# Split products in passes of 264, 256 and 260 columns, and the first gated convolution shared out anew

**Profiler page.** The page is one execution under the profiler, slowest core; times in us unless marked ns, Lnnn a source line. Parts: engine busy times, 40 slices in busy tenths (PEclk is TensorE's granted clock), DMA queues, the critical chain, the costliest instruction groups (busy, mean ns, idle before and its releaser), DMA issues. The chain is left out here.

```text
span 472.7 us, 9736 instructions; the slowest of 8 cores (470.3 to 472.7 us)
## 1 busy us (share of the span) xinstructions
PE 462.7 (98%) x3932; PEld 454.6 (96%) x3932; DVE 302.1 (64%) x652; ACT 195.4 (41%) x402; POOL 127.9 (27%) x160
## 2 busy tenths in 40 slices
PE   8899999999999999999999999989999999999997
PEld 8799999999999999999999999878899999999997
DVE  3876998669999999999834324673015655654000
ACT  5867757544544444444645235645242010010000
POOL 1424201224444444444011020223023323321000
PEclk9999999999999999999999999998999999999999
DMA  8999545545655555555555554541578999999920
GB/s 212 323 346 333 183 144 191 184 151 187 190 185 181 178 180 182 181 187 177 197 186 185 179 179 155 172 165 46 168 196 244 293 291 292 298 286 307 296 82 17
DMA packets 28268, 96.03 MB, mean 203 GB/s; under 512 B 3136, under 2 KB 5056, under 8 KB 28224
## 3 DMA queue, kind: packets, MB, share of 16 engines
q1 hardware_dynamic: 27936, 95.12, 64.3%
q10 hardware_dynamic: 288, 0.30, 0.3%
HBM read 94.87 MB, written 0.54 MB: 202 GB/s over the span
## 5 line engine op out<-in xcount | busy, mean ns | idle before, releaser
L1279 PE MATMUL banks<-h_hi,w_hi 128*128 128x260 f32 x512 | 147.0, 287 | 2.3 <-DVE w_lo L851 2.1
L1280 PE MATMUL banks<-h_lo,w_hi 128*128 128x260 f32 x512 | 144.5, 282 | 0.0
L1281 PE MATMUL banks<-h_hi,w_lo 128*128 128x260 f32 x512 | 144.5, 282 | 0.0
L851 DVE TENSOR_TENSOR w_lo<-w_raw,w_hi 128x1024 fp32r<-128x1024 f32 (+1 forms) x95 | 115.9, 1241 | 21.6 <-ACT w_hi L549 21.6
L488 POOL TENSOR_SCALAR tb<-zb,par 128x260 f32<-128x260 f32 (+1 forms) x88 | 83.6, 950 | 120.5 <-DVE zb L1061 116.6
L1279 PEld LDWEIGHTS banks<-h_hi,w_hi 128*128 128x128 f32 x512 | 96.3, 188 | 3.3 <-DVE w_lo L851 2.7
L1284 PE MATMUL banks<-hq,w_raw 128*128 128x131 f32 (+1 forms) x832 | 96.9, 277 | 0.0
L1280 PEld LDWEIGHTS banks<-h_lo,w_hi 128*128 128x128 f32 x512 | 96.4, 188 | 0.0
L1281 PEld LDWEIGHTS banks<-h_hi,w_lo 128*128 128x128 f32 x512 | 96.3, 188 | 0.0
L1284 PEld LDWEIGHTS banks<-hq,w_raw 128*128 128x128 f32 x832 | 94.2, 190 | 0.7
L549 ACT ACTIVATE w_hi<-w_raw 128x1024 fp32r<-128x1024 f32 (+1 forms) x95 | 92.1, 1015 | 3.9 <-DMA w_raw<-w_stream 3.8
(11 more groups left out here) (158 smaller groups left out, 494.2 us busy)
## 6 DMA issues: line engine op xcount, KB each, us to landing
w_raw<-w_stream SPq DMA_DIRECT2D x175, 512.0 KB, 3.8
par<-x_t SPq DMA_DIRECT2D x3, 260.0 KB, 10.2
out_t<-par SPq DMA_DIRECT2D x8, 65.5 KB, 3.0
ws<-w_s SPq DMA_DIRECT2D x1, 512.0 KB, 17.4
bs<-b_s SPq DMA_DIRECT2D x1, 512.0 KB, 18.0
w_raw<-w_stream SPq DMA_DIRECT2D x2, 128.0 KB, 3.6
w_raw<-w_stream SPq DMA_DIRECT2D x1, 256.0 KB, 4.7
par<-conv SPq DMA_DIRECT2D x1, 240.0 KB, 17.7
```

The costliest lines, as they stand in the source:

```text
L851: nc.vector.tensor_tensor(w_lo[:, s, part], w_raw[:, s, part], w_hi[:, s, part].bitcast(F32), ALU.subtract).then_inc(lower_dve, 1)
L1279: nc.tensor.matmul(to, hi, m_hi, start=first, stop=False)
L1280: nc.tensor.matmul(to, hi, m_lo, start=False, stop=False)
L1281: mm = nc.tensor.matmul(to, lo, m_hi, start=False, stop=last)
```

**Starting point.**

| | before |
|---|---|
| time, median of 3 runs | 473.48 us (472.76 to 474.51) |
| profiled execution: span of the slowest core | 472.7 us |
| spans of the 8 cores | 470.3 to 472.7 us |
| TensorE busy | 462.7 us (98%), 3932 passes |
| VectorE busy | 302.1 us (64%) |
| ScalarE busy | 195.4 us (41%) |
| GpSimd busy | 127.9 us (27%) |
| granted TensorE clock, mean of a core | 0.996 to 1.000 |

**Computes.**

```python
def conv_ffn(x, g_norm, w_in, conv_w, conv_b, w_out):
    h = rms_norm(x, g_norm)
    hu = causal_depthwise_conv(h @ w_in, conv_w, conv_b)      # width 3
    gate, up = jnp.split(hu, 2, axis=-1)
    return (jax.nn.silu(gate) * up) @ w_out

def chunked_sgu(x, g_norm, w_in, g_v, w_s, b_s, w_out):
    h = rms_norm(x, g_norm)
    z = jax.nn.gelu(h @ w_in, approximate=False)
    u, v = jnp.split(z, 2, axis=-1)
    ...
    return y.reshape(b, s, SGU_WIDTH) @ w_out

def reference(x, ...):                       # D_MODEL 1024, D_FF 2816, all float32
    x = x + chunked_sgu(x, ...)
    x = x + conv_ffn(x, ...)
    k_band, v_band = shared_kv(x, ...)
    x = x + swa_sink_attention(x, k_band, v_band, ...)
    x = x + conv_ffn(x, ...)
    return x
```

**Change tried.** The upper and lower halves of an activation now lie side by side in one tensor, `h_hi | h_lo`. The first pass multiplies `w_hi` by the last 4 columns of the upper half and all 260 of the lower half, 264 columns, into bank columns 0 to 263. The second multiplies `w_hi` by the first 256 columns of the upper half, into columns 4 to 259. The third multiplies `w_lo` by the 260 columns of the upper half, into columns 4 to 263. So the last 4 columns of the result lie in two places, 0 to 3 and 260 to 263, and are added after the bank has been read: by GpSimd (`add_tail`) in the mixer and the first up-projection, by VectorE elsewhere. With 258 columns, in the down-projection, the passes have 260, 256 and 258. In the first feed-forward ScalarE makes the first tap, GpSimd the product and its lower half.

```diff
@@ TensorE @@
                     if split_index(c) is not None:
-                        nc.tensor.matmul(to, hi, m_hi, start=first, stop=False)
-                        nc.tensor.matmul(to, hi, m_lo, start=False, stop=False)
-                        mm = nc.tensor.matmul(to, lo, m_hi, start=False, stop=last)
+                        tail = width - MAIN
+                        nc.tensor.matmul(bank[:, 0:width + tail], hi, moving[:, MAIN:], start=first, stop=False)
+                        nc.tensor.matmul(bank[:, tail:width], hi, moving[:, 0:MAIN], start=False, stop=False)
+                        mm = nc.tensor.matmul(bank[:, tail:width + tail], lo, moving[:, 0:width], start=False,
+                                              stop=last)
@@ layout; MAIN = 256, TAIL = 4, WIDE = 264 @@
-        h_hi = sb("h_hi", [P, KT, W], F32R)
-        h_lo = sb("h_lo", [P, KT, W], F32R)
+        h = sb("h", [P, KT, 2 * W], F32R)
+        h_hi, h_lo = h[:, :, 0:W], h[:, :, W:]
@@ GpSimd @@
+            def add_tail(j, g, slot):
+
+                pool.wait_ge(group_free, g + 1)
+                nc.gpsimd.tensor_tensor(zb[:, slot, 2 + WIDE - TAIL:2 + WIDE], zb[:, slot, 2 + WIDE - TAIL:2 + WIDE],
+                                        zb[:, slot, 2:2 + TAIL], ALU.add).then_inc(tail_added, 1)
...
-            taps(0, FU0, W)
+            for j in range(2 * FT + 4):
+                if j < 2 * FT:
+                    add_tail(2 * KT + j, FU0 + j, j % 3)
+                if j >= 3 and j % 2 == 1:
+                    n = (j - 3) // 2
+                    if n:
+                        pool.wait_ge(c_hi_done, n)
+                        nc.gpsimd.tensor_tensor(c_lo[:, n - 1, :], ab[:, (n - 1) % 2, F0:W],
+                                                c_hi[:, n - 1, :].bitcast(F32), ALU.subtract).then_inc(c_ready, 1)
+                    if n < FT:
+                        pool.wait_ge(taps_done, 2 * (n + 1))
+                        pool.wait_ge(silu_done, n + 1)
+                        nc.gpsimd.tensor_tensor(ab[:, n % 2, :], sbuf[:, n % 2, :], tb[:, (2 * n + 1) % 4, :],
+                                                ALU.mult).then_inc(prod_done, 1)
@@ ScalarE @@
+                def first_tap(j):
+                    f = j // 2 + FT * (j % 2)
+                    c = COL_CONV + f
+                    act.wait_ge(tail_added, 2 * KT + j + 1)
+                    if j >= 4:
+                        act.wait_ge(prod_done, j // 2 - 1)
+                    nc.scalar.activation(tb[:, j % 4, :], zb[:, j % 3, TAIL + 2:TAIL + 2 + W], ACT.Identity,
+                                         bias=par[:, c + 3 * 2 * FT:c + 3 * 2 * FT + 1],
+                                         scale=par[:, c + 2 * 2 * FT:c + 2 * 2 * FT + 1]).then_inc(tap_first, 1)
@@ VectorE, after the mixer's output and the down-projection @@
+                    if width > MAIN:
+                        first = width - MAIN
+                        tail = slice(cols.stop - first, cols.stop)
+                        link(nc.vector.tensor_tensor(xT[:, dt, tail], banks[:, bank_of(g), 0:first], xT[:, dt, tail],
+                                                     ALU.add))
```

More of the change, by code:

```diff
@@ L36 @@
 SHIFT = 3
+MAIN = 2 * P
+TAIL = W - MAIN
+WIDE = W + TAIL
 V0 = 0
@@ L160, in early_goal @@
     return goals[j] if j < len(goals) else split_goal(V0 + j)
+Z0 = (TAIL, 0)
 def first_column(g):
@@ L251, in build @@
         ones_tail = sb("ones_tail", [P, 2], F32)
-        r_bc = sb("r_bc", [P, W], F32)
+        r_bc = sb("r_bc", [P, WIDE], F32)
         acc = sb("acc", [P, 3 * P], F32)
@@ L258, in build @@
         work_at = plan[0]
-        zb = sb("zb", [P, 3, W + 4], F32)
+        zb = sb("zb", [P, 3, WIDE + 4], F32)
         tb = sb("tb", [P, 4, W], F32)
@@ L263, in build @@
         after_work = plan[0]
-        q_hi = sb("q_hi", [P, PAIRS, P], F32R, work_at + 3200)
+        q_hi = sb("q_hi", [P, PAIRS, P], F32R, work_at + 3232)
         q_lo = sb("q_lo", [P, PAIRS, P], F32R)
         big = max(plan[0], after_work)
[L269 to L272, removed]
+        y = sb("y", [P, KT, 2 * W], F32R, big)
+        y_hi, y_lo = y[:, :, 0:W], y[:, :, W:]
+        u_sb = sb("u_sb", [P, KT, 2 * W], F32, big)[:, :, W:]
         v_tok = sb("v_tok", [P, 2, D], F32)
@@ L280, in build @@
         bs = sb("bs", [P, KT, P], F32)
-        c_hi = sb("c_hi", [P, FT, W], F32R, big)
-        c_lo = sb("c_lo", [P, FT, W], F32R)
+        c = sb("c", [P, FT, 2 * (W - F0)], F32R, big)
+        c_hi, c_lo = c[:, :, 0:W - F0], c[:, :, W - F0:]
         c_sb = sb("c_sb", [P, FT, W2], F32, big)
@@ L287, in build @@
         kx = sb("kx", [P, 2, W], F32)
-        kr = sb("kr", [P, 2, W], F32)
+        kr = sb("kr", [P, 2, WIDE], F32)
         ksq = sb("ksq", [P, 2, 3 * P], F32)
         q_roots = sb("q_roots", [P, 3, NH + 1], F32)
-        vr = sb("vr", [P, 2, W], F32)
+        vr = sb("vr", [P, 2, WIDE], F32)
         vk_tok = sb("vk_tok", [P, 3, 2 * P], F32)
@@ L338, in build @@
         sums_read = sem("sums_read")
+        tail_added = sem("tail_added")
         gelu_done = sem("gelu_done")
@@ L363, in build @@
         bias_done = sem("bias_done")
+        key_added = sem("key_added")
+        value_added = sem("value_added")
         ksq_done = sem("ksq_done")
@@ L461, in _ @@
             add_squares(0, W)
-            add_squares(1, W)
+            def add_tail(j, g, slot):
+                pool.wait_ge(group_free, g + 1)
+                nc.gpsimd.tensor_tensor(zb[:, slot, 2 + WIDE - TAIL:2 + WIDE], zb[:, slot, 2 + WIDE - TAIL:2 + WIDE],
+                                        zb[:, slot, 2:2 + TAIL], ALU.add).then_inc(tail_added, 1)
+            for j in range(2):
+                add_tail(j, V0 + j, j % 3)
+            for k in range(1, KT):
+                if k + 1 < KT:
+                    add_tail(k + 1, V0 + k + 1, (k + 1) % 3)
+                pool.wait_ge(sq_done, KT + k + 1)
+                if k > 1:
+                    pool.wait_ge(sq_added, 7 + k - 1)
+                nc.gpsimd.tensor_tensor(acc[:, 0:W], acc[:, 0:W], sqb[:, k % 2, 0:W], ALU.add).then_inc(sq_added, 1)
             pool.wait_ge(ws_landed, 16)
@@ L470, in _ @@
                                     channel_multiplier=0).then_inc(w_last_masked, 1)
+            for j in range(KT, KT + 5):
+                add_tail(j, V0 + j, j % 3)
             pool.wait_ge(last_mixed, 1)
             for g in range(KT):
+                if g >= 2 and g % 2 == 0:
+                    j = KT + 4 + g // 2
+                    add_tail(j, V0 + j, j % 3)
                 if g >= 2:
@@ L535, in _ @@
             add_squares(4, W1)
-            taps(1, GU0, W2)
+            pool.wait_ge(conv_landed, 16)
+            for j in range(2 * FT):
+                f = j // 2 + FT * (j % 2)
+                c = COL_CONV + 4 * 2 * FT + f
+                p = FT + j // 2
+                pool.wait_ge(group_free, GU0 + j + 1)
+                pool.wait_ge(prod_done, p - 1)
+                nc.gpsimd.tensor_scalar(tb[:, j % 4, 0:W2], zb[:, j % 3, 2:2 + W2],
+                                        par[:, c + 2 * 2 * FT:c + 2 * 2 * FT + 1],
+                                        par[:, c + 3 * 2 * FT:c + 3 * 2 * FT + 1],
+                                        ALU.mult, ALU.add).then_inc(tap_first, 1)
         @block.scalar
@@ L570, in keep_factors @@
                 act.wait_ge(r_full, n + 1)
-                nc.scalar.activation(r_bc[:, q0:W], banks[:, 7, 0:W - q0], ACT.Copy).then_inc(r_done, 1)
+                if q0 == 0:
+                    nc.scalar.activation(r_bc[:, 0:TAIL], banks[:, 7, MAIN:W], ACT.Copy)
+                nc.scalar.activation(r_bc[:, TAIL + q0:], banks[:, 7, 0:W - q0], ACT.Copy).then_inc(r_done, 1)
             every, late = slice(0, W), slice(Q0, W)
@@ L605, in _ @@
                 split_to(early_goal((8, 8, 9, 9, 10), j))
-                act.wait_ge(group_free, V0 + j + 1)
+                act.wait_ge(tail_added, j + 1)
                 if j >= 4:
                     act.wait_ge(vt_full, j - 3)
-                nc.scalar.activation(v_last[:, j, :], zb[:, j % 3, 2 + 2 * P:2 + W], ACT.Gelu).then_inc(v_last_done, 1)
-                nc.scalar.activation(tb[:, j % 4, :], zb[:, j % 3, 2:2 + W], ACT.Gelu).then_inc(gelu_done, 1)
+                nc.scalar.activation(v_last[:, j, :], zb[:, j % 3, 2 + WIDE - TAIL:2 + WIDE],
+                                     ACT.Gelu).then_inc(v_last_done, 1)
+                nc.scalar.activation(tb[:, j % 4, :], zb[:, j % 3, 2 + TAIL:2 + WIDE], ACT.Gelu).then_inc(gelu_done, 1)
                 if j == 0:
@@ L628, in _ @@
                     keep_tokens(KT - 4 + j)
-                act.wait_ge(group_free, U0 + j + 1)
-                nc.scalar.activation(u_sb[:, j, :], zb[:, (KT + j) % 3, 2:2 + W], ACT.Gelu).then_inc(gelu_done, 1)
+                act.wait_ge(tail_added, KT + j + 1)
+                nc.scalar.activation(u_sb[:, j, :], zb[:, (KT + j) % 3, 2 + TAIL:2 + WIDE], ACT.Gelu).then_inc(gelu_done, 1)
```

(73 more changed lines are left out.)

21 lines of the change are left out of this document (8 added, 13 removed).

**Outcome.** Change in run time: +0.8%.

The kernel became slower: the ratio to the kernel before is 1.008, 95% interval 1.0054 to 1.0106, which is 3.8 us. Its two undisturbed executions took 477.29 and 477.87 us, against 472.76 to 474.51 us before; two others, 490.2 and 490.5 us, had cores at a clock of 0.93 to 0.94 and are left out of the ratio. On single cores the change is smaller.

The account below looks back on a forecast made before the run. TensorE was taken as the limit where the change acts. From 473.5 us, 5.6 us for shorter 256-column passes came off and 1.1 us was added, giving 469.0 us, range 465.0 to 475.0.

Parts of the forecast that it names:

- a pass of exactly 256 columns would be 9.5 ns shorter: In each split tile, the one pass of exactly 256 columns was estimated at 109.5 ns, 9.5 ns less, once a tile.
- a further step in a pass: In TensorE's split passes, columns beyond 256 were assumed, without a row showing it, to add an extra cost.
- 590 tiles times 9.5 ns, 5.6 us: Gain counted on 590 of 752 tiles (7.1 us for all), given start-up, transfers and a near-full VectorE in the mixer.
- the 112 ns of the native passes: Native products of 131 columns, 802 passes in 90 us, the shortest of three pass kinds compared with split widths.
- tail additions at the turns, "some 1 us in all": At the turns between products, the tail additions were to cost some 1 us in all, entered as 1.1 us.
- No columns saved: In a split tile, passes of 264 + 256 + 260 columns equal 3 x 260, so TensorE has no fewer columns.
- TensorE the limit of the up-projection: In the first up-projection TensorE is busy throughout, 56.00 us with 469 passes; relieving VectorE alone buys nothing.
- The rival that I named, 476 us: The 11 ns belong to every split pass, nothing returns, turns lengthen: 476 us; slower by over 0.5% had 0.12.
- VectorE to be relieved in the up-projection: VectorE, full at 40.00 of 40.00 us, loses product and lower half (0.41 and 0.42 us once in two groups).

**Why the prediction was wrong.**

The prediction was 469.0 us with 465 to 475 us, faster at 0.58; measured were 477.29 and 477.87 us, 0.8% slower.

**The step that failed: a pass of exactly 256 columns would be 9.5 ns shorter.** I took it that columns beyond 256 open a further step in a pass, and counted 590 tiles times 9.5 ns, 5.6 us. There is no such step. With one width in each group of the down-projection, the distance between the starts of two split passes was 120.2 ns at 260 columns, 120.0 at 256, 113.5 at 240, 111.5 at 224, 111.3 at 192 and 110.8 at 128. So a pass of 256 columns costs what one of 260 does, and 264 + 256 + 260 are 3 x 260. Inside the new kernel's tiles, the distance behind a pass of 256 columns was 118.2 ns in the up-projection, 1.8 ns less than the 120.0 ns of before and not 9.5, and its neighbours took that back (122.0 ns behind 264 columns, 121.3 behind 260): a tile took 361.5 ns instead of 360.1, and in the down-projection 358.2 instead of 358.8. So the gain was nil, and the gain was the only reason for forecasting faster.

The rows could not show a step. I had read 119.4 and 118.7 ns for passes of 260 and 258 columns from counts in windows, which take in two passes from before the window; from start to start it was 120.0 and 119.6 ns. Both widths lie above 256, so a fixed part in every pass and a step beyond 256 columns look alike in them. And the 112 ns of the native passes, which I took as a sign of a pass without the extra step, is nearly the floor of 111 ns that the narrow split passes reach: it says nothing of a step at 256. The Trainium skill, in "TensorE: Matmul & The Clock Gate", section "LDWEIGHTS (loading the stationary operand)", gives a weight load as columns over 1.2, which for 128 columns is an estimate of 107 ns. By that rule, a floor just above it would be the weight load's, and the measured 111 ns agrees; no run here changed the weights' width, so the cause of the floor is not shown. The same page of the Trainium skill, in "Back-to-back issue gap", has 262 cycles for 256 columns as the gap of a matmul by itself, 109 ns; the split pass, with a weight load each, measured 120.0 ns, and the measurement decides.

**The term that was too small: tail additions at the turns, "some 1 us in all".** This is the main cause of the measured loss. With the new passes kept and the tail additions left out, the ratio to before fell from 1.008 to 1.002, so they cost about 0.6%, 2.8 us (0.3 to 0.9% by the two intervals). In the stretches: TensorE reached the mixer's output product at 66.0 us instead of 64.8 (24 cores with, 40 without them in the mixer), and 1.1 us of that is its wait for the token tiles that ScalarE copies out of PSUM, which grew from 0.9 to 2.0 us. The stretch from the down-projection to the end of the values took 44.2 us and 43.7 without the additions, and the turn to the attention's output product 5.4 us and not 5.0 on cores whose clock stayed whole. I had priced the operation, not its place. On VectorE it is 0.16 to 0.31 us long, and on GpSimd 0.20 us at its shortest. But one that fell into a weight split of VectorE took 1.12 us, another stood behind two mask operations of GpSimd, 2.66 us together, and ScalarE's gelu waited for each, with the token tiles behind it.

**What held.** No columns saved; TensorE the limit of the up-projection, so that moving VectorE's work alone buys nothing: with three passes of 260 columns and only the work moved, the ratio was 0.9997 (0.9983 to 1.001). The rival that I named, 476 us, had the right sign and mechanism: nothing comes back from the passes, and the tail additions with a late GpSimd lengthen the turns. I gave slower by over 0.5% a chance of only 0.12.

**What missed without cost.** I expected VectorE to be relieved in the up-projection. It stayed at 39.77 of 40.00 us, since its taps took 604 instead of 531 ns in the mean once the product and its lower half ran on GpSimd, and 684 ns with only the work moved. TensorE did not wait for it, so nothing came of it.

**What stays open.** The passes themselves lengthen the mixer's output product and up-projection by 0.6 us, in every kernel with the new passes and in none without, tail additions or not. It is the 1.4 ns a tile named above; why the neighbours of the pass of 256 columns take more than it gives is not shown. On cores whose clock stayed whole, the stretches up to the attention's output product add up to 2.9 us, and what lies behind was 0.4 us shorter, which leaves 2.5 of the 3.8. With the new passes and additions alone, the cores at a clock of 1.000 took 472.8 us in the mean (14 of them) against 470.0 (63 of them) for the kernel before, measured beside it, 2.8 us, and the slowest core's time rose by 2.9 us. So most of the loss is there without any lowered clock, and what the whole change showed beyond it rests on two executions.

In the attention the clock of some cores falls for a while, in the profiles of all kernels: on 2 of 8 cores before, 5 after, 5 with the passes and additions alone, but 4 with the work moved alone. There the output product of the attention took 21.0 to 22.3 us instead of 20.6, and the slowest core sets the time. Over all executions that the ratios rest on, such cores were not more frequent with the new passes and additions alone (18 of 32) than in the kernel before, measured beside it (81 of 144), but a mean clock of 0.993 or less was: 7 of 32 and 5 of 16 with the whole change, against 12 of 144. Whether the longer waits caused that is not settled.

**What to carry to other kernels.**

Before a rearrangement is made for the sake of a supposed step in an instruction's cost, vary that one size in a stage where nothing else limits, with one width to a group: one kernel gives the whole curve. Where TensorE is busy throughout a stage, an extra operation of 0.2 us does nothing there; the same operation counts where one product hands over to the next, and on an engine that works in order it costs what stands ahead of it too, here 2.66 us of masks for an addition of 0.97 us. So leave such an addition out of the products whose results are waited for, or put it behind the work that is waited for and ahead of work that nobody waits for; no run here tried another place.

**What the runs showed of the hardware that was not expected.**

- Split passes with a weight load each stood no closer than 110.8 ns apart in the mean of a group at the full clock, be they 128 or 192 columns wide (110.8 and 111.3 ns); 224 columns took 111.5 ns, 240 took 113.5 and 256 took 120.0.
- A GpSimd operation on 4 columns took 0.20 us at its shortest, 0.37 us in the mean of 60, and 1.26 us beside a VectorE subtraction of 1024 columns. The Trainium skill, "GPSIMD Engine Reference", section "1. Specifications", has GpSimd's access to SBUF shared with VectorE, with contention where VectorE has two SBUF inputs, as that subtraction has; the trace agrees, 1.26 us beside 1.23 us. Which began first mattered: on core 5, the 36 additions that began at least 11 ns into a weight split or a convolution tap of VectorE ended 0.06 us after it, and the ten that began within 10 ns of a tap's start took 0.20 us.
- Moving 0.8 us of work every two groups from VectorE to GpSimd left VectorE as busy as it was, 40.00 of 40.00 us, as its remaining convolution taps became longer (531 to 684 ns in the mean).
